# Expert outputs: scaled by slot and added row by row into the stream in memory, gathers three blocks ahead, w_v chunk 0 and the final norm's gain loaded ahead

### Which function is being tuned?

```python
D_MODEL = SEQ = 1024; N_GROUPS = 4; EXPERTS_PER_GROUP = 4; TOP_K = 2; D_EXPERT = 256

def hierarchical_moe(xn, wg, bg, we, be, w_gate, w_up, w_down):
    t = xn.reshape(N, D)
    g_logits = t @ wg + bg
    g_prob = softmax(g_logits); g_idx = argmax(g_logits)
    g_w = g_prob[g_idx]
    e_sel = (t @ we + be).reshape(N, N_GROUPS, EXPERTS_PER_GROUP)[g_idx]
    top_v, top_i = lax.top_k(e_sel, TOP_K)
    top_w = softmax(top_v) * g_w
    gates = scatter of top_w over the 16 experts
    h = silu(t @ w_gate[e]) * (t @ w_up[e]) * gates[e]      # for each expert e
    return sum over e of h @ w_down[e]

def reference(...):
    h = x
    for layer in range(2):
        if layer == 1:
            k, v, F = shared_kv(h, kv_norm, w_k, w_v, w_f, b_f)
        hn = rmsnorm(h, mix_norm[layer])
        h = h + (pool_mixer(hn, ...) if layer == 0 else forgetting_attention(hn, w_q, w_o, k, v, F))
        hn = rmsnorm(h, ffn_norm[layer])
        h = h + hierarchical_moe(hn, ...)
    return rmsnorm(h, final_norm)
```

### What was edited?

The output of a block is scaled by the combine weight of its slot when ACT copies it, and POOL adds its 128 rows with an indirect, accumulating DMA to the token's rows in `h_d`, which holds the stream; padding slots go to 128 spare rows. An addition is issued when the one before has landed. `y_d`, its filling and the sixteen gathers of each layer's end are gone; at the end `h` is loaded from `h_d`. The weights by slot come from new small tables on DVE (`slot_tables`, `slot_weights`) and 16 matmuls on TensorE (`weigh_slots`). Token gathers are issued three blocks ahead, the first three before the block program starts. Chunk 0 of `w_v` and the gain of the final norm are loaded earlier. In the norm before the v projection DVE makes `xhat` in place of ACT, v tiles follow one tile sooner, and all eight output tiles of the final norm have a buffer of their own. Both layers store `h` to `h_d` beside `xn`.

```diff
@@ -147,11 +148,13 @@
         put([("gain", [P, D], F32), ("wr", [P, K, LG], F32), ("br", [P, G + NE], F32)], RT[2], RT[2] + CH * 4)
         put([("xg", [P, 2, D], F32), ("xT_hi", [P, 2, D], F32R),
              ("xT_lo", [P, 2, D], F32R)], A, A + 3 * CH * 4)
-        put([("slot_of", [P, 2 * T, P], BF16)], A, A + REG)
+        put([("blk_of", [P, 2 * T, NB], BF16), ("wt_of", [P, 2 * T, 3, NB], BF16),
+             ("slot_of", [P, 2 * T, P], BF16)], R[2 * L], R[2 * L] + 2 * 4096)
         put([("y", [P, 2, D], F32), ("act", [P, FE], F32), ("silu", [P, FE], F32), ("aT_hi", [P, FE], F32R),
              ("aT_lo", [P, FE], F32R), ("t4", [P, T, G], F32), ("gw", [P, T], F32), ("m1", [P, T], F32),
              ("e2", [P, T], F32), ("es", [P, T, E], F32), ("place", [P, T, E], F32), ("o12", [P, 2, T, E], F32),
-             ("m2", [P, T], F32), ("tok_i", [P, NB], I32), ("tab_i", [P, 3, NB], I32)], B, B + 2 * CH * 4)
+             ("m2", [P, T], F32), ("ws", [P, NB], F32), ("wt_rest", [P, 2, T], F32),
+             ("wt_part", [P, 3, 2, T], BF16), ("to", [P, 2, NB], F32), ("to_i", [P, NB], I32), ("tok_i", [P, NB], I32), ("tab_i", [P, 3, NB], I32)], B, B + 2 * CH * 4)
 
         put([("lg", [P, T, G + NE], F32), ("gm", [P, T], F32), ("gi", [P, T], F32), ("og", [P, T, G], F32),
...
@@ -196,9 +199,10 @@
     xhat = at("xhat", [P, 2, D], F32, RAW0 + 2 * CH * 4)
     square = at("square", [P, D], F32, RAW0 + 3 * CH * 4)
     zf = at("zf", [P, 2, S], F32, RAW0 + 3 * CH * 4)
-    fin_gain = at("fin_gain", [P, D], F32, R[1])
-    fin_out = at("fin_out", [P, 4, D], F32, R[1] + 4096)
-    fin_junk = at("fin_junk", [P, D], F32, R[1] + 5 * 4096)
+    fin_gain = at("fin_gain", [P, D], F32, FIN0)
+    fin_out = at("fin_out", [P, T, D], F32, RAW0)
+    fin_junk = at("fin_junk", [P, D], F32, RAW0 + T * 4096)
+    wv_raw = at("wv_raw", [P, CH], F32, R[0] + 2 * 4096)
 
     ps = nc.alloc_psum_tensor("ps", [P, 8, 512], F32)
...
@@ -206,9 +210,8 @@
         return ps[:, a:a + n, :].rearrange("p b n -> p (b n)")
 
 
-    xn_d = nc.dram_tensor("xn_d", [S, D], F32)
-    y_d = nc.dram_tensor("y_d", [BLOCKS * P, D], F32)
-    h_d = nc.dram_tensor("h_d", [S, D], F32)
+    xn_d = nc.dram_tensor("xn_d", [S + 1, D], F32)
+    h_d = nc.dram_tensor("h_d", [S + P, D], F32)
     kh_d = nc.dram_tensor("kh_d", [HEADS, HD, S], F32)
     ql_d = nc.dram_tensor("ql_d", [HEADS, HD, S], F32)
...
@@ -364,8 +371,9 @@
     def hi(act, s, m, gain=None):
 
         act.wait_ge(loaded[s][m % 2], 32 * LOADS[s, m])
-        act.wait_ge(used[s], m)
-        src = raw_at(s, m % 2)
+        if m >= BLOCKS + 1 + (s == 0):
+            act.wait_ge(used[s], m)
+        src = wv_raw[:, :] if (s, m) == PROJ[0] else raw_at(s, m % 2)
         if gain is None:
             return act.activation(w_hi[:, s, :], src, ACT.Copy).then_inc(hi_done[s], 1)
...
@@ -538,6 +546,7 @@
         for t in range(T):
             sp.wait_ge(xn_done, T * L + t + 1)
             sp.dma_start(xn_d[t * P:(t + 1) * P, :], m["xn"][:, t % 2, :]).then_inc(xn_out[t % 2], 16)
+            sp.dma_start(h_d[t * P:(t + 1) * P, :], (h0, h1)[L][:, t, :]).then_inc(h_moved[t], 16)
         for q in range(2):
             sp.wait_ge(xn_out[q], 64 * (L + 1))
         sp.wait_ge(eid_done, L + 1)
@@ -549,49 +558,37 @@
 
             load_expert(sp, L, table(0, b), b, place, table(1, b))
 
-        def store_y(b, par):
-            sp.wait_ge(y_act, L * BLOCKS + b + 1)
-            sp.dma_start(y_d[bass.ds(b * P, P), :], m["y"][:, par, :]).then_inc(y_out[par], 16)
-
         def body(b, par, place, first, last):
             if not isinstance(b, int) or b + 3 < BLOCKS:
                 load_block(b + 3, later(place, 3))
-            if not first:
-                store_y(b - 1, 1 - par)
 
         def no_load(b, par, place, last):
             if not isinstance(b, int) or b + 3 < BLOCKS:
                 for s in range(3):
                     sp.sem_inc(block_in[s][place[0]], 32)
-            if last:
-                sp.sem_inc(y_out[par], 16)
-
-        def flush(b, par, place, last):
-            store_y(b - 1, 1 - par)
-            no_load(b, par, place, last)
-
-        def skip(b, par, place, last):
-            sp.sem_inc(y_out[1 - par], 16)
-            no_load(b, par, place, last)
 
         for b in range(1, 3):
             load_block(b, (b, 0))
-        sp.wait_ge(y_cleared, 16)
+        if L == 0:
+            proj_load(sp, 0)
 
         def skip_two(b, place):
             for q in range(2):
-                sp.sem_inc(y_out[q], 16)
                 if not isinstance(b, int) or b + q + 3 < BLOCKS:
                     for s in range(3):
                         sp.sem_inc(block_in[s][(place[0] + q) % 3], 32)
 
-        blocks(sp, L, body, flush, skip, skip_two, lambda: store_y(BLOCKS - 1, 0))
+        blocks(sp, L, body, no_load, no_load, skip_two, lambda: None)
 
     def proj_load(sp, i):
         w = (w_v, w_k, w_q[0], w_o[0])[i // 4]
         s, m = PROJ[i]
         c = i % 4
         src = w.rearrange("(p k) n -> p k n", k=K)[:, :, c * 256:(c + 1) * 256]
+        if i == 0:
+            for t in range(2, 4):
+                sp.wait_ge(h_moved[t], 32)
+            return load(sp, wv_raw[:, :], loaded[s][m % 2], [src[:, 0:4, :], src[:, 4:8, :]])
 
         sp.wait_ge(lo_done[s], m if i < 3 else m - 1)
...
@@ -625,18 +622,21 @@
             if L == 0:
 
                 sp.wait_ge(consts, 1)
-                sp.dma_start(y_d[LEAST * P:, :].rearrange("(p b) (c n) -> p (b c) n", p=P, n=P),
-                             bc(ones[:, :].unsqueeze(1), [P, (BLOCKS - LEAST) * D // P, P])).then_inc(y_cleared, 16)
+                sp.dma_start(xn_d[S:S + 1, :].rearrange("o (c n) -> (o c) n", n=P), ones[0:K, :])\
+                  .then_inc(spare_rows, 16)
+                sp.dma_start(h_d[S:S + P, :].rearrange("p (c n) -> p c n", n=P),
+                             bc(ones[:, :].unsqueeze(1), [P, K, P])).then_inc(spare_rows, 16)
             sp_moe(sp, L)
             if L == 1:
                 break
 
-            proj_load(sp, 0)
+            sp.wait_ge(y_all, 1)
             for t in range(T):
-                sp.wait_ge(y_added, t + 1)
-                sp.dma_start(h_d[t * P:(t + 1) * P, :], h0[:, t, :]).then_inc(h_moved[t], 16)
-                if t in (3, 5, 7):
-                    proj_load(sp, (t - 1) // 2)
+                if t == 2:
+                    sp.wait_ge(lo_done[PROJ[0][0]], PROJ[0][1] + 1)
+                sp.dma_start(h0[:, t, :], h_d[t * P:(t + 1) * P, :]).then_inc(h_moved[t], 16)
+            for i in range(1, 4):
+                proj_load(sp, i)
 
             for d, row in ((q2_d, HD), (q2_d, HD + 1), (k2_d, HD + 2), (k2_d, HD + 3)):
                 sp.dma_start(d[:, row, :].rearrange("h (c n) -> h c n", n=P),
@@ -697,13 +697,14 @@
             for t in range(T):
                 sp.wait_ge(oT_ps, t + 1)
                 sp.dma_start(h1[:, t, :], h_d[t * P:(t + 1) * P, :]).then_inc(h_moved[t], 16)
-        sp.wait_ge(used[1], M_MOE1[1] + BLOCKS)
-        sp.dma_start(fin_gain[:, :], final_norm.unsqueeze(0).partition_broadcast(P)).then_inc(gains_in, 16)
+            sp.dma_start(fin_gain[:, :], final_norm.unsqueeze(0).partition_broadcast(P)).then_inc(gains_in, 16)
+        sp.wait_ge(y_all, 2)
+        for t in range(T):
+            sp.dma_start(h1[:, t, :], h_d[t * P:(t + 1) * P, :]).then_inc(h_moved[t], 16)
         for t in range(T):
             sp.wait_ge(fin_done, t + 1)
-            sp.dma_start(out[0, t * P:(t + 1) * P, :], fin_out[:, t % 4, :]).then_inc(out_done[t % 4], 16)
-        for q in range(4):
-            sp.wait_ge(out_done[q], 16 * T // 4)
+            sp.dma_start(out[0, t * P:(t + 1) * P, :], fin_out[:, t, :]).then_inc(out_done, 16)
+        sp.wait_ge(out_done, 16 * T)
         for s in range(3):
...
@@ -725,6 +726,7 @@
         pool.wait_ge(tok_done, L + 1)
         for q in range(2):
             pool.wait_ge(xn_out[q], 64 * (L + 1))
+        pool.wait_ge(spare_rows, 32)
 
         def gather(b, par):
             if not isinstance(b, int) or b >= 2:
@@ -739,40 +741,64 @@
             pool.tensor_copy(idx_now[:, par:par + 1], m["tok_i"][:, bass.ds(b, 1)]).then_inc(idx_done, 1)
             pool.wait_ge(idx_done, L * BLOCKS + b + 1)
 
-            pool.tensor_tensor(idle[:, :], halfneg[:, 0:1], halfneg[:, 0:1], ALU.add).then_inc(idle_done, 1)
+            pool.tensor_tensor(idle[:, 0:1], halfneg[:, 0:1], halfneg[:, 0:1], ALU.add).then_inc(idle_done, 1)
             pool.indirect_dma_start(
                 out=m["xg"][:, par, :], out_offset=None, in_=xn_d[:, :],
                 in_offset=bass.IndirectOffsetOnAxis(ap=idx_now[:, par:par + 1].bitcast(U32), axis=0),
             ).then_inc(gathered[L][par], 16)
 
+        def scatter(b, par):
+            pool.wait_ge(y_act, L * BLOCKS + b + 1)
+            if not isinstance(b, int) or b >= 1:
+                pool.wait_ge(y_out[L][1 - par], 8 * (b + par))
```

(261 more changed lines are left out.)

### What does the profiler show before the change?

The page is one execution under the profiler, slowest core; times in us unless marked ns, Lnnn a source line. Parts: engine busy times, 40 slices in busy tenths (PEclk is TensorE's granted clock), DMA queues, the critical chain, the costliest instruction groups (busy, mean ns, idle before and its releaser), DMA issues.

```text
span 1417.5 us, 24484 instructions
## 1 busy us (share of the span) xinstructions
PE 1212.5 (86%) x7434; PEld 1053.9 (74%) x7434; DVE 786.0 (55%) x1096; ACT 679.5 (48%) x1078; POOL 206.9 (15%) x362
## 2 busy tenths in 40 slices
PE   3894999999468999999989999998999599999930
PEld 3894787878356998787878888888999488787720
DVE  4447765776274323222168888885313767665827
ACT  3231766766364322212167777774104267666712
POOL 4001211111261130000000010100001111111026
PEclk9897999999769999999999999999999799999975
DMA  8812987986492264454675444432402199798837
GB/s 285 273 56 97 384 292 282 392 332 231 166 363 90 64 197 119 131 151 148 153 207 142 135 137 129 132 109 75 152 1 105 63 361 349 255 339 309 331 148 270
DMA packets 114951, 281.88 MB, mean 199 GB/s; under 512 B 15216, under 2 KB 48624, under 8 KB 114800
## 3 DMA queue, kind: packets, MB, share of 16 engines
q1 hardware_dynamic: 100576, 229.41, 47.6%
q0 software_dynamic: 14080, 50.34, 10.3%
q10 hardware_dynamic: 144, 0.52, 0.1%
HBM read 268.69 MB, written 74.45 MB: 242 GB/s over the span
## 4 chain that ended last, share of the span: by engine, by line
PE 70%; issue 7%; DMA 7%; DVE 6%; ACT 4%; POOL 3%; SPq 2%; POOLq 0%; ACTq 0%; DVEq 0%
PE ps L408 17%; PE ps L410 16%; PE ps L409 16%; PE ps L1545 5%; PE ps L1787 3%; PE ps L1803 2%; PE ps L1774 2%; DMA xn_d<-xn 2%; PE ps L1804 2%; PE ps L1775 2%; POOL yg L766 2%; PE ps L1561 2%; PE ps L1812 1%; DVE w_lo L385 1%; DMA k<-k_d 1%
## 5 line engine op out<-in xcount | busy, mean ns | idle before, releaser
L385 DVE TENSOR_TENSOR w_lo<-raw,w_hi 128x2048 fp32r<-128x2048 f32 x70 | 159.6, 2288 | 50.0 <-ACT w_hi L382 47.5
L408 PE MATMUL ps<-w_hi,xT_hi 128*128 128x512 f32 x368 | 152.0, 413 | 10.0 <-DVE w_lo L385 7.8
L410 PE MATMUL ps<-w_hi,xT_lo 128*128 128x512 f32 x368 | 145.5, 395 | 0.0
L409 PE MATMUL ps<-w_lo,xT_hi 128*128 128x512 f32 x368 | 144.2, 392 | 0.0
L382 ACT ACTIVATE w_hi<-raw 128x2048 fp32r<-128x2048 f32 x66 | 125.9, 1914 | 24.5 <-PE ps L410 23.5
L1454 DVE TENSOR_REDUCE neg_max<-ps 128x1 f32<-128x1024 f32 (+7 forms) x128 | 96.5, 755 | 35.4 <-PE ps L1776 23.0
L1078 ACT ACTIVATE group_hi<-ps 128x512 fp32r<-128x512 f32 (+2 forms) x192 | 87.6, 491 | 57.1 <-PE ps L1787 53.1
L1462 DVE TENSOR_TENSOR group_lo<-ps,group_hi 128x512 fp32r<-128x512 f32 (+2 forms) x192 | 100.2, 550 | 15.3 <-ACT group_hi L1078 13.8
L408 PE MATMUL ps<-hT_hi,w_hi 128*128 128x512 f32 x256 | 100.2, 391 | 2.1 <-issue 2.1
L409 PE MATMUL ps<-hT_lo,w_hi 128*128 128x512 f32 x256 | 99.7, 389 | 0.0
L410 PE MATMUL ps<-hT_hi,w_lo 128*128 128x512 f32 x256 | 99.7, 389 | 0.0
(11 more groups left out here) (240 smaller groups left out, 3179.5 us busy)
## 6 DMA issues: line engine op xcount, KB each, us to landing
raw<-in_w_gate SPq DMA_DIRECT2D x72, 512.0 KB
raw<-in_w_up SPq DMA_DIRECT2D x72, 512.0 KB
raw<-in_w_down SPq DMA_DIRECT2D x72, 512.0 KB
y_d<-y SPq DMA_DIRECT2D x46, 512.0 KB, 9.2
raw_third<-in_w_gate SPq DMA_DIRECT2D x32, 512.0 KB
raw_third<-in_w_up SPq DMA_DIRECT2D x32, 512.0 KB
raw_third<-in_w_down SPq DMA_DIRECT2D x32, 512.0 KB
xn_d<-xn SPq DMA_DIRECT2D x16, 512.0 KB, 2.6
```

Source lines behind the costliest of these rows:

```text
L385: dve.tensor_tensor(w_lo[:, s, :], src, w_hi[:, s, :].bitcast(F32), ALU.subtract).then_inc(lo_done[s], 1)
L408: pe.matmul(o, a_hi, b_hi, start=first, stop=False)
L409: pe.matmul(o, a_hi, b_lo, start=False, stop=False)
L410: return pe.matmul(o, a_lo, b_hi, start=False, stop=last)
```

### What were the times without the change?

| quantity | value |
|---|---|
| time, median of 3 | 1420.62 us (1419.99 to 1429.77) |
| profiled execution | 1419.38 us, its span 1417.5 us, mean granted clock 0.941 |
| TensorE busy | 1212.5 us, 86% of the span |
| VectorE, ScalarE, GpSimd busy | 786.0, 679.5, 206.9 us |
| moved by DMA | 281.88 MB, mean 199 GB/s |
| gather of `yg`, issue to landing, median | 6.8 us |
| load of a tile of `h` from `h_d`, median | 3.2 us |
| norm step of POOL at the last tile (L720, L721) | 1.18 and 1.60 us |
| v projection, first matmul | at 411.59 us of the span |

### Faster or slower?

Run time went down by 0.66%.

| | before | changed |
|---|---|---|
| time, median | 1423.53 us (18 runs) | 1413.12 us (18 runs) |
| ratio, with its 95% interval | | 0.9934 [0.9916, 0.9952] |
| span of the profiled execution | 1417.5 us | 1410.8 us |
| GpSimd busy | 206.9 us | 341.2 us |
| share of the chain of waits that is an adding DMA | none | 17% |

The change gives 0.66%, about 10 us, where 28 us were forecast. The profiled execution of the kernel before took 1419.38 us, 4 us under its median, so the two profiles differ by 6.7 us only.

The account below looks back on a forecast made before the run. TensorE was taken to set the pace in both expert stages, with waiting between them. Sum: 1420.6 - 17 - 15 - 5 - 2 + 6 + 5 = 1393 us, between 1368 and 1430.

Parts of the forecast that it names:

- the head: Before the first expert stage: block 1's gather no longer late, -5 us, and the clearing of `y_d` gone, -2 us.
- 5 us for slips: Expert stages: each scatter waits for the one before, a chain about as long as a block; +5 us.
- The rival that had been written down: Expert stages: scatters land in 10 to 11 us, 12 us a block, some 80 us net lost, near 1470 us; slower 0.19.
- The forecast pace of 9.4 us: Layer 0's expert stage: 24 blocks from 144.07 to 370.48 us, 9.4 us each.
- Tables and slot matmuls: Ahead of or inside block 0: tables on DVE and 16 small matmuls, +3 us for each layer, +6.
- the earlier gather of block 1: Head: block 1 no longer waits for a gather issued at 134.74 that lands 9.33 us later; -5 us.
- the removed clearing of `y_d`: Head: clearing goes, but TensorE is busy 22.03 of 24 us beside it, so only -2 us.
- The tail of layer 1: Last y copy to the end: 55 us becomes about 40 with scatter, loads, norm steps and final store; -15 us.
- The tail of layer 0: Last y copy to v tiles: v tiles start near 394 instead of about 412, with scatter 8 us; -17 us.

### Why was the prediction right in direction and too large?

**The cause of the result.** The change removed 37.6 us from the head and the two tails, and gave 28.1 us back inside the two expert stages. In layer 0, which lost 18.4 us of these, the cause is one serial chain: an addition of a block's rows is issued only when the one before has landed. A link of it took 10.38 us, while the blocks had been 9.43 us apart, and 22 x (10.38 - 9.43) = 21 us is close to the 18.4 us. When even and odd blocks of layer 0 were added to two separate regions, so that each addition waited for the one two blocks back, the stage fell from 227.3 to 209.8 us (207.5 us before the change), the gap from the last y copy to the first v matmul from 29.6 to 25.2 us, and the kernel from 1416.4 to 1402.6 us. In that kernel the stage behind layer 0 was reached 22 us earlier (`w_f` scaled at 422.6 instead of 444.7 us); the time fell by 13.8 us only, as layer 1, which works on other values there, took 6 us longer. That version leaves half of the sum out of the stream, so it shows the cause and is no repair.

**How the chain reaches TensorE.** POOL issues both the additions and the gathers, in program order. While it waits for a landing, the next gather waits behind it. In layer 0 POOL waited 103.1 us for landings, and TensorE stood 12.6 us for gathered blocks, a wait that the same stage did not list before the change. The other 5.7 us of the stage's growth are for the most part the clock: TensorE was busy 207.0 us instead of 201.4 with the same matmuls, at a mean granted clock of 0.98 instead of 1.00. It fell to the lower level (1.2 GHz) for some 4 us twice, behind waits of 2.4 and 3.2 us for a gathered block, which accounts for about 4 of the 5.7 us; with two separate regions the clock was 1.00 again and the busy time 201.5 us. Issuing the gathers three blocks ahead in the program did not prevent the waits: there are two buffers, so the gather of block b + 3 still needs the transposes of block b + 1, and in time it comes no sooner.

**The step that failed: the price of the chain.** The forecast had named the chain, said that it is about as long as a block, and put down 5 us for slips, without a sum. Its own numbers gave more: landings of 8.0 us (gathers) to 9.2 us (block stores) and 1.4 us of POOL's work make a link of 9.4 to 10.6 us, and 22 links at the upper end are 26 us in one layer. Measured in layer 0, a landing took 8.7 us on average and POOL's copies, pauses and waits between landing and issue 1.7 us, which is the 10.4 us. The stages lost 28.1 us where 5 had been set down; these 23 us are more than the 18 us that are missing from the gain, and the other terms made up the rest. The rival that had been written down (12 us a link, some 80 us lost) was the right mechanism with a link 2.6 us longer than a block where it was 1.0 us longer, and its sum does not close: 48 x 2.6 = 125 us less 39 us of gains is 86 us, which ends near 1507 and not near 1470 us. There were 23 blocks a layer and not 24: POOL gathers one block past the last. The forecast pace of 9.4 us came out right by chance: (370.48 - 144.07) / 24 from the landing of block 1's gather is the same as (370.48 - 162.99) / 22 from y copy to y copy.

**The add itself.** The same 4 KB rows written without adding landed in 3.4 us at best instead of 6.0 (median 7.4 instead of 9.3), and saved about 1.5 us of all 16 DMA engines for each block; with layer 1's adds replaced in this way the kernel took 1402.65 us. The Trainium skill, in Collectives: The Full Stack, section The bandwidth ceiling, says of ReduceScatter, whose adds are made in the DMA engines, that it is slow because an add needs two source reads and not because of the arithmetic; the dearer packets here agree, though no run tells the two reasons apart. The Trainium skill, in DMA: Bandwidth & Descriptors, section Anatomy of one DMA, fits a GpSimd-issued transfer with 2.0 us plus its bytes over 436 GB/s, which is an estimate of 3.2 us for 512 KB; the quickest plain indirect store took 3.4 us, so the trace agrees for the quickest, while the median took 7.4 in the loaded stage and the quickest adding one 6.0.

**Layer 1 is another matter.** There blocks had been (1362.49 - 1145.84) / 22 = 9.85 us apart, so the chain had only half a microsecond a block to take. When the odd blocks were added to a region of their own in layer 1 alone, the stage went from 226.3 to 222.7 us and the kernel took 1417.0 us, which is no gain. Of layer 1's 9.7 us, 6.4 are idle time of TensorE (17.2 us against 10.8 before) and 3.3 longer busy time for the same matmuls (209.2 against 205.9). The idle time grew by 4.0 us of waits for gathered blocks and by pauses that are put down to issue, 5.0 us instead of 2.5. The waits for gathered blocks went with two regions, and also with plain stores in place of the adds, still one behind the other. The DMA share from 1300 to 1350 us rose from 0.83 to 1.04, and ScalarE stood 7.0 us for weights, where before it did not; but TensorE waited no longer for split weights than before (3.3 us against 3.5), so late weights are not shown to have cost anything (stretch, busy PE, PEld, DVE, ACT, POOL, clock, DMA share and GB/s, before and then changed):

```profile
1300.00:1350.00 50.00, 47.37 (x228) 38.11 (x227) 40.44 (x29) 36.26 (x32) 4.06 (x9) 1.00 0.83 331
```

```profile
1300.00:1350.00 50.00, 44.85 (x217) 36.34 (x215) 34.62 (x24) 35.01 (x32) 24.26 (x30) 1.00 1.04 364
```

Without the add ScalarE's waits for weights vanished and TensorE stood 11.6 us, close to the 10.8 before. Yet the stage was as long as with two regions, 222.6 us, since TensorE was busy 211.0 us with the same matmuls at a mean clock of 0.96: it ran at the lower level from 1221 to 1227, from 1343 to 1347 and from 1361 to 1366 us, behind pauses of 2.7, 2.6 and 4.5 us. The first two are put down to issue, where the kernel before has pauses of 1.3 us at most; what makes them longer stays open. The third, a wait for a drain on VectorE, is as long before the change. These are single executions: with one chain and adds, layer 1 took 225.3 to 232.8 us in four of them, so a difference of 4 us in it is little more than scatter.

**Tables and slot matmuls** were counted as 3 us a layer. From `xT_lo` of block 0 to the first y copy it took 18.20 us instead of 17.50 in layer 1, and 28.25 instead of 27.60 in layer 0. They cost less than 1 us a layer, since they fit beside the first block.

**Head.** The forecast gave 5 us to the earlier gather of block 1 and 2 us to the removed clearing of `y_d`, because TensorE was busy beside it. The sum of 7 was near the measured 4.6, but by luck, as the parts were wrong. From the issue of the last `xn` store to the landing of block 1's gather it was 36.7 us before and 37.0 us after: the earlier gather gave nothing, since POOL runs a drain after block 0's gather and issues the next at 129.35 us, about 6.5 us after it, as before. The clearing was worth more: with a 7680 KB store put back at its place the kernel lost 9 us. TensorE's 22 busy us in 24 had been read as proof that little was lost there. It was no proof. The first store of `xn` was behind the clearing in the queues, and the chain of waits of the kernel before shows it:

```profile
39.26 24.40 DMA xn_d<-xn
```

The router's share of each tile waits for those stores, so TensorE stood 1.7 us when the store landed, and behind this pause its granted clock was 0.50, the lower level, from 66 to 74 us. From 64 to 76 us it was 0.57 in the kernel before and with the store put back, and 1.00 in all six profiled executions without the clearing; 12 x (1 - 0.57) = 5.2 us is about what the last `xn` store moved (from 107.38 to 102.06 us). That the clock is most of the head's gain follows from these numbers; no run changed it alone.

**Tails.** The tail of layer 1 was forecast to win 15 us and won 19.5: POOL's norm step took 2.0 us a tile where 1.18 + 1.60 = 2.78 had been counted (that was the step of one tile, the sixth; the last took 0.7), while the first tile of `h` landed in 7.33 us instead of 3.2; all eight loads are issued at once, which may be why. The tail of layer 0 was forecast to win 17 us; from last y copy to first v matmul it went from 40.8 to 29.6 us, 11.2 us won. The last addition was issued 6 us behind the last y copy, waiting its turn in the chain, and landed 7 us later, and POOL then walked through the skipped blocks until 404.6 us, although the first tile's squares were summed at 402.1. The forecast had counted 8 us for the landing, and neither the turn nor the walk. With two separate regions in layer 0 the last addition was issued 2.1 us behind the last y copy and the gap was 25.2 us.

### What carries over to other kernels?

A serial chain is priced by its link against the pace of the work it serves, to the tenth of a microsecond, and multiplied by the number of links; "about as long as a block" is not a number. Take for the link the landing time of the slowest similar transfer under the same load (here 9.2 + 1.4 = 10.6 us against the measured 10.4), add the issuing engine's own instructions, and ask what else that engine issues in order behind the wait. Work that is removed from the DMA queues in a stage where TensorE looks busy can still be worth its time, if later steps of each tile wait for it: here a pause of 1.7 us was followed by 5 us lost at the lower clock. When a stage keeps its length although a wait has gone, look at busy time and granted clock of the same instructions before looking for another wait.

### What had not been expected of the hardware

- An adding indirect DMA of 128 rows of 4 KB kept GpSimd busy for 1.6 us at issue, a gather of the same rows 1.0 us; its quickest landing was 6.0 us against 3.4 us for the plain indirect store.
- The same stage of the same program differed between executions by more than the differences sought: layer 0 with one chain took 225.9, 227.3, 228.1, 229.7 and 233.4 us in five executions, in which TensorE's busy time for the same matmuls went from 207.0 to 210.5 us at granted clocks of 0.98 to 0.96. With the additions split over two regions it took 209.8 and 209.9 us, 201.5 and 201.6 us of them busy at 1.00.
